# Attention's transposes ahead of the half products, its value products ahead of the scores, and one gate load earlier

## The chip, the cores and the metric

The kernel runs on one core of one Trainium2 chip. Its time is the device time of one execution in microseconds (us); the median of three runs of the kernel before is 1414.13 us (1413.67 to 1414.36). The engines are called PE (matrix products), DVE (vector), ACT (scalar functions and copies), POOL (elementwise) and SP (issues transfers). ACT issues some transfers too.

## The reference

One decoder block over 1024 tokens and 1024 channels, in float32:

```python
h = rmsnorm(x, norm_g)
proj = h @ w_in            # split in sb_q, sb_k, sb_v, sb_z, hg_q, hg_f, hg_i, hg_z, gate_logits
z = q @ k.T * d ** -0.5    # 8 heads of 128 channels; keys strictly before the query
w = exp(log_sigmoid(z) + sum of log_sigmoid(-z) over the keys between)   # stick-breaking weights
sb_o = w @ v
# HGRN2: f = lb + (1-lb) sigmoid(hg_f), a recurrent state per head, rmsnorm of its output
y = sigmoid(gate_sb) * ((sb_o * silu(sb_z)) @ w_sb_proj) \
  + sigmoid(gate_hg) * ((hg_o * silu(hg_z)) @ w_hg_proj)
out = rmsnorm(x + y @ w_out, final_norm_g)
```

## The kernel before, in words

**Products.** A float32 product is made of three products of rounded parts (high by high, low by high, high by low). The input projection works on pairs of panels of 128 columns, and each pair by seven smaller block products P1 to P7 (run in the order P1, P6, P7, P5, P2, P3, P4). `project` (line 1572) issues half of one block product at a time: six matmuls of 128x512. One pair is 14 such half products, and a head has four pairs (query/key, value/z, HGRN's query/forget, HGRN's input/z). The first two are the *first half* of the head, the other two its *second half*; in each half the half products are the 28 *points* u = 0 to 27. After the eight heads come eight pairs of gates, and then the projections of the two branches and the output projection.

**Attention rides on the second half.** Queries are treated in eight blocks of 128, j = 0 to 7. For block j, PE makes the scores (`scores`, line 1591), ACT makes two sigmoids of them into `beta` and `kappa` (`sigmoids`, line 793), DVE scans and multiplies them into the weights (`weigh`), PE transposes the weights tile by tile into the bank `turned` (`turn`, line 1607), ACT copies that bank into `wT` (`take_turned`, line 785), and PE multiplies `wT` with the values into the bank `attended` (`attend_sb`, line 1619; "values" below). Blocks 0 to 3 have one group of transposes each, blocks 4 to 7 have two, written (j, 0) with four tiles and (j, 1) with j - 3 tiles. There is one bank `turned` and one buffer `wT`, and `attended` holds four blocks of queries; `finish_sb` (line 805) copies it into `o_sb` after block 3 and after block 7.

**What sets the order.** Each engine has its own list, written out by hand, and runs it in that order. The tables at the top say at which point a piece stands: `QK_AT` for scores, `TURN_AT` for transposes and their copies, `PV_AT` for values, `FINISH_AT` for the copies of `attended`. The engines meet at semaphores. Three of their waits matter here:

```python
need(act, pv_done, 8 * h + j)            # take_turned: wT is free once the values of block j-1 are done
need(pe, wT_ready, TURNS * h + g)        # turn: turned is free once the group before has been copied
if j == 4: pe.wait_ge(sb_taken, 2 * h + 1)   # attend_sb: attended is free once finish_sb(h, 0) is done
```

ACT also splits the weights' high parts (`split`), and at point 13 runs three functions over 128x1024 for HGRN's forget gate (lines 895, 897 and 900, called the forget chain). SP loads weights and stores results in one list; a store that waits holds up all behind it.

Of the kernel before, what the change touches and what calls it, by code (L numbers as in the profile page):

```python
# [59 lines left out]
N_GATE_PAIRS = N_GATE_PANELS // 2  # L60
# [4 lines left out]


QK_AT = {0: 0, 2: 1, 4: 2, 6: 3, 8: 4, 11: 5, 14: 6, 17: 7}
TURN_AT = {3: (0, 0), 5: (1, 0), 7: (2, 0), 9: (3, 0), 12: (4, 0), 13: (4, 1), 15: (5, 0), 16: (5, 1),
           18: (6, 0), 19: (6, 1), 21: (7, 0), 22: (7, 1)}
PV_AT = {4: 0, 6: 1, 8: 2, 10: 3, 14: 4, 17: 5, 20: 6, 23: 7}  # L70
FINISH_AT = {10: 0, 23: 1}

HIGH_AT = {19: 0, 22: 1, 25: 2}
V_AT, I_AT = 1, 5
# [23 lines left out]
def turn_group(j, part):  # L98

    return j if j < 4 else 4 + 2 * (j - 4) + part  # L100


TURNS = 12


def score_banks(j):
# [5 lines left out]
def need(engine, semaphore, value):  # L112

    if isinstance(value, int) and value <= 0:
        return
    engine.wait_ge(semaphore, value)
# [9 lines left out]
def build(nc, x, norm_g, w_in, b_gate, lb_logits, hg_norm_g, w_sb, w_hg, w_out, final_g, out):  # L126
    ctx = ExitStack()
    with ctx:
# [298 lines left out]
        def _(sp):  # L427
# [35 lines left out]
            def store_hg(h):  # L463
                sp.wait_ge(hg_norm, h + 1)
                sp.dma_start(ohg_d[h], hq[:, :]).then_inc(hg_stored, 16)
# [15 lines left out]
            def store_gate(g, i):  # L481
                sp.wait_ge(gate_made[i], g + 1)
                sp.dma_start(gate_d[2 * g + i], gate_out[i][:, :]).then_inc(gate_stored[i], 16)
# [36 lines left out]
            load_gate_pair(3)  # L520
            store_gate(0, 0)
            store_gate(1, 1)
            store_hg(HEADS - 1)
            for g in range(2, N_GATE_PAIRS):
                if g + 2 < N_GATE_PAIRS:
                    load_gate_pair(g + 2)
                elif g + 2 == N_GATE_PAIRS:
                    for t in range(2):
                        load_panel(t, w_sb[0], t * P)
                store_gate(g - 1, 0)  # L530
                store_gate(g, 1)
# [152 lines left out]
        def _(act):  # L684
# [54 lines left out]
            for k in range(KT):  # L739
                g = KT + k  # L740
# [10 lines left out]
            def take_c11(n, dst):  # L751

                copy(halfs(dst, 0), pair_bank(n, P1)).then_inc(first_taken, 1)
# [82 lines left out]
            def high_part(h, i):  # L836
                hi, raw, made = ((qk_hi, scT, 1), (pair_hi, pair_raw, 2), (quad_hi, quad_raw, 4))[i]
                act.wait_ge(product_made, 4 * h + made)
                if i == 2:

                    act.wait_ge(wtr_done, TURNS * h + turn_group(6, 1) + 1)
                nc.scalar.activation(hi[:, :], raw[:, :], ACT.Copy, scale=float(P)).then_inc(part_hi, 1)
# [27 lines left out]
            def second_half(h):  # L870

                for u in range(POINTS):
                    pair, p = u // PAIR_POINTS + 2, u % PAIR_POINTS
                    n = 4 * h + pair
                    if u in TURN_AT and TURN_AT[u][1] == 0:
                        take_turned(h, *TURN_AT[u])
                    pair_point(pair, n, p)
                    if u == 9:
                        act.wait_ge(product_done, PRODUCTS * n + P2 + 1)
                        need(act, hg_stored, 16 * h)  # L880
                        take_c11(pair, hq)
                    if u == PAIR_POINTS + 9:
                        act.wait_ge(product_done, PRODUCTS * n + P2 + 1)
                        act.wait_ge(pv_done, 8 * h + 8)
                        take_c11(pair, turn_in)
                    if u == V_AT:
                        take_tokens(v_tok, 4 * h)
                        sigmoids(h, 0)
                    if u in TURN_AT and TURN_AT[u][1] == 1:
                        take_turned(h, *TURN_AT[u])  # L890
                    if QK_AT.get(u, 0) > 0:
                        sigmoids(h, QK_AT[u])
                    if u == 13:
                        act.wait_ge(block_taken, 5 * (4 * h + 2) + 4)
                        nc.scalar.activation(forget[:, :], forget[:, :], ACT.Sigmoid).then_inc(hf_sig, 1)
                        act.wait_ge(hf_sig, h + 1)
                        nc.scalar.activation(forget[:, :], forget[:, :], ACT.Identity, scale=one_m_lb[:, bass.ds(h, 1)],
                                             bias=lb[:, bass.ds(h, 1)]).then_inc(forget_ready, 1)
                        act.wait_ge(forget_ready, h + 1)
                        nc.scalar.activation(hk[:, :], forget[:, :], ACT.Identity, scale=-1.0, bias=1.0).then_inc(hk_ready, 1)  # L900
                    if u == 15:
                        act.wait_ge(block_taken, 5 * (4 * h + 2) + 5)
                        act.wait_ge(first_taken, 4 * h + 3)

                        need(act, hg_norm, h)
                        nc.scalar.activation(scT[:, :], hq[:, :], ACT.Sigmoid).then_inc(hq_sig, 1)
                    if u in FINISH_AT:
                        finish_sb(h, FINISH_AT[u])
                    if u in HIGH_AT:
                        high_part(h, HIGH_AT[u])  # L910
# [41 lines left out]
            for g in range(N_GATE_PAIRS):  # L952
# [3 lines left out]
                for p in range(PAIR_POINTS):  # L956
                    u = p + PAIR_POINTS * g
# [97 lines left out]
        def _(dve):  # L1055
# [154 lines left out]
            def prepare_quads(h):  # L1210
                even, odd = grow(1)
                multiply_totals(h, 1, even, odd)

                dve.wait_ge(wtr_done, TURNS * h + TURNS)
                for b in range(2):
# [314 lines left out]
        def _(pe):  # L1530
# [76 lines left out]
            def turn(h, j, part):  # L1607
                g = turn_group(j, part)
                pe.wait_ge(w_done, 8 * h + j + 1)
                if j == 0:  # L1610

                    pe.wait_ge(tok_ready, 4 * h + 2)
                need(pe, wT_ready, TURNS * h + g)
                n = (j + 1) * P
# [4 lines left out]
            def attend_sb(h, j):  # L1619
                pe.wait_ge(wT_ready, TURNS * h + turn_group(j, 1 if j >= 4 else 0) + 1)  # L1620
                if j == 0:
                    pe.wait_ge(tok_ready, 4 * h + 2)
                if j == 4:
                    pe.wait_ge(sb_taken, 2 * h + 1)
                for i in range(j + 1):
                    last = mm(tile(attended, j % 4), v_tok[:, i, :], wT[:, i, :], start=i == 0, stop=i == j)  # L1626
                last.then_inc(pv_done, 1)

            def attend_hg(a, u):
# [4 lines left out]
                if u == 0:  # L1634
# [3 lines left out]
                    pe.wait_ge(sb_taken, 2 * a + 2)  # L1638
                    pe.wait_ge(wT_ready, TURNS * a + TURNS)
                    sum_up(halfs(hb, 0), halfs(qk_hi, 0), halfs(qk_lo, 0))  # L1640
# [81 lines left out]
            def second_half(h):  # L1722
                for u in range(POINTS):
                    pair = u // PAIR_POINTS + 2
                    if u in TURN_AT and TURN_AT[u][1] == 0 and TURN_AT[u][0] >= 4:
                        turn(h, *TURN_AT[u])
                    project(pair, 4 * h + pair, u % PAIR_POINTS)
                    if u == V_AT:
                        turn_values(h)
                    if u in TURN_AT and not (TURN_AT[u][1] == 0 and TURN_AT[u][0] >= 4):  # L1730
                        turn(h, *TURN_AT[u])
                    if u in QK_AT:
                        scores(h, QK_AT[u])
                    if u in PV_AT:
                        attend_sb(h, PV_AT[u])


            for i in range(4):
# [112 lines left out]
```

## Time and profile before

| | |
|---|---|
| median of 3 runs | 1414.13 us (1413.67 to 1414.36) |
| the profiled execution's own time | 1411.06 us |
| its span, first to last instruction | 1409.3 us |
| PE busy | 1343.4 us, 95% |
| DVE busy | 935.4 us, 66% |
| POOL busy | 725.7 us, 51% |
| ACT busy | 584.6 us, 41% |
| PE in the chain that ended last | 75% |

An engine's busy share says how full it is, not whether it sets the end. A wait is the idle time of an engine just before an instruction, with what ended it. PE's matmuls overlap, so that a matmul of 0.39 us starts 0.23 us after the one before; lengths of pieces on PE are therefore read from start to start.

### The profile page before, as it was taken

The numbers are of one execution on the slowest core, as the hardware profiler recorded it, in microseconds if no ns is written. First come the engines' busy times: TensorE is split into PE (matmuls) and PEld (weight loads), VectorE is DVE, ScalarE is ACT, GpSimd is POOL, SyncE is SP. The second block draws the span as 40 slices with busy tenths as digits, with TensorE's granted clock in tenths as the row PEclk, the third lists the DMA queues.
The fourth block names the chain that finished last, engine by engine and source line by source line (L and its number), as shares of the span: only waits on it lengthen the run. The fifth ranks groups of instructions, "written<-read, shape, count | busy, mean of one in ns | idle before, by whom it ended". The sixth has DMA issues, their size and how long they took to land.

```text
span 1409.3 us, 23093 instructions
## 1 busy us (share of the span) xinstructions
PE 1343.4 (95%) x8408; PEld 1117.7 (79%) x8408; DVE 935.4 (66%) x1066; ACT 584.6 (41%) x966; POOL 725.7 (51%) x488
## 2 busy tenths in 40 slices
PE   5689999999999999999999999998989899999998
PEld 4568888888878878888888887887878778788886
DVE  4827976976886886797696698687635345545323
ACT  8326346345435625635634543562444422101131
POOL 6655754565555564475466555555568713323210
PEclk8799999999999999999999999999999999999999
DMA  5121121111121131112111121113454456434502
GB/s 150 30 75 31 61 73 47 62 31 60 60 63 60 31 91 60 31 62 75 45 62 31 60 74 49 60 31 105 155 189 135 150 207 192 138 100 124 194 31 104
DMA packets 134349, 119.41 MB, mean 85 GB/s; under 512 B 10096, under 2 KB 116592, under 8 KB 134256
## 3 DMA queue, kind: packets, MB, share of 16 engines
q1 hardware_dynamic: 125040, 92.84, 20.9%
q10 hardware_dynamic: 9216, 25.17, 5.2%
q8 instruction: 79, 1.29, 0.4%
q14 instruction: 14, 0.11, 0.0%
HBM read 88.63 MB, written 29.36 MB: 84 GB/s over the span
## 4 chain that ended last, share of the span: by engine, by line
PE 75%; DVE 8%; POOL 6%; issue 4%; ACT 3%; DMA 2%; ACTq 0%; SPq 0%; DVEq 0%; POOLq 0%
PE banks L1544 40%; PE banks L1796 11%; PE banks L1818 6%; PE banks L1626 5%; PE banks L1602 3%; POOL b_lo L596 3%; DVE scT L1291 2%; PE banks L1616 2%; POOL b_sum L596 2%; ACT b_hi L686 1%; PE banks L1685 1%; DVE hk L1059 1%; DMA w_raw<-in_w_in 1%; PE banks L1660 1%; PE banks L1687 1%
## 5 line engine op out<-in xcount | busy, mean ns | idle before, releaser
L1544 PE MATMUL banks<-a_hi,b_hi 128*128 128x512 f32 x1120 | 464.6, 415 | 32.8 <-DVE a_lo L1059 11.3
L1544 PE MATMUL banks<-a_hi,b_lo 128*128 128x512 f32 x1120 | 443.2, 396 | 0.0
L1544 PE MATMUL banks<-a_lo,b_hi 128*128 128x512 f32 x1120 | 442.3, 395 | 0.0
L596 POOL TENSOR_TENSOR b_lo<-w_raw,b_hi 128x512 fp32r<-128x512 f32 x108 | 167.6, 1563 | 247.0 <-ACT b_hi L686 247.0
L1544 PEld LDWEIGHTS banks<-a_hi,b_hi 128*128 128x128 f32 x1120 | 213.7, 191 | 77.7 <-issue 28.0
L596 POOL TENSOR_TENSOR b_lo<-b_sum,b_hi 128x512 fp32r<-128x512 f32 x120 | 173.5, 1446 | 164.4 <-ACT b_hi L686 164.4
L1544 PEld LDWEIGHTS banks<-a_hi,b_lo 128*128 128x128 f32 x1120 | 213.1, 190 | 47.9
L1544 PEld LDWEIGHTS banks<-a_lo,b_hi 128*128 128x128 f32 x1120 | 214.5, 191 | 37.5
L1161 DVE TENSOR_TENSOR_SCAN kappa<-kappa 128x128 f32<-128x128 f32 (+3 forms) x64 | 95.0, 1484 | 100.7 <-ACT kappa L803 100.7
L686 ACT ACTIVATE b_hi<-b_sum 128x512 fp32r<-128x512 f32 x120 | 75.6, 632 | 161.1 <-POOL b_sum L596 160.9
L670 POOL TENSOR_TENSOR w_lo<-w_raw,w_hi 128x1024 fp32r<-128x1024 f32 x20 | 55.7, 2787 | 142.3 <-ACT w_hi L686 142.3
L596 POOL TENSOR_TENSOR b_sum<-w_raw 128x512 f32<-128x512 f32 x72 | 108.3, 1505 | 1.4 <-PE banks L1544 1.4
L1059 DVE TENSOR_TENSOR u<-banks,u 128x512 f32<-128x512 f32 x81 | 55.5, 685 | 44.4 <-ACT u L686 43.7
L686 ACT ACTIVATE w_hi<-w_raw 128x1024 fp32r<-128x1024 f32 x20 | 21.0, 1060 | 148.1 <-DVE y_sum L1059 85.4
L686 ACT ACTIVATE wT<-banks 128x512 f32<-128x512 f32 (+2 forms) x96 | 47.5, 495 | 82.5 <-PE banks L1616 82.5
L1626 PEld LDWEIGHTS banks<-wT,v_tok 128*128 128x128 f32 x576 | 73.7, 191 | 3.7
L686 ACT ACTIVATE b_hi<-t 128x512 fp32r<-128x512 f32 x40 | 25.2, 630 | 122.7 <-POOL t L596 122.7
L1626 PE MATMUL banks<-wT,v_tok 128*128 128x128 f32 x576 | 74.5, 274 | 0.0
L596 POOL TENSOR_TENSOR b_lo<-t,b_hi 128x512 fp32r<-128x512 f32 x40 | 55.6, 1389 | 33.8 <-ACT b_hi L686 33.8
L1059 DVE TENSOR_TENSOR hq<-hq,forget 128x512 f32<-128x512 f32 (+1 forms) x64 | 59.8, 935 | 18.6 <-PE banks L1666 9.4
L1059 DVE TENSOR_TENSOR hk<-hk,forget 128x512 f32<-128x512 f32 x56 | 72.0, 1285 | 0.0
L1059 DVE TENSOR_TENSOR beta<-beta,kappa 128x128 f32<-128x128 f32 (+3 forms) x64 | 70.4, 1100 | 2.2
(194 smaller groups left out, 2507.5 us busy)
## 6 DMA issues: line engine op xcount, KB each, us to landing
w_raw<-in_w_in SPq DMA_DIRECT2D x72, 512.0 KB, 5.0
gate_d<-gate_out SPq DMA_DIRECT2D x16, 512.0 KB, 3.4
gate_in<-gate_d ACTq DMA_DIRECT2D x32, 256.0 KB, 2.7
x_tok<-in_x SPq DMA_DIRECT2D x8, 512.0 KB, 6.3
z_d<-z_out SPq DMA_DIRECT2D x8, 512.0 KB, 2.7
hz_d<-z_out SPq DMA_DIRECT2D x8, 512.0 KB, 2.7
osb_d<-o_sb SPq DMA_DIRECT2D x8, 512.0 KB, 6.0
ohg_d<-hq SPq DMA_DIRECT2D x8, 512.0 KB, 2.6
```

The costliest lines, as they stand in the source:

```text
L596: return nc.gpsimd.tensor_tensor(dst, a, b, op)
L670: nc.gpsimd.tensor_tensor(lo, w_raw[:, t % 2, :, :], hi.bitcast(F32), ALU.subtract).then_inc(panel_ready, 1)
L686: return nc.scalar.activation(dst, src, ACT.Copy)
L1059: return v.tensor_tensor(dst, a, b, op)
L1161: v.tensor_tensor_scan(back, back, back, 1.0, ALU.mult, ALU.min).then_inc(scan_done, 1)
L1291: v.reciprocal(quarter(scT, i), quarter(scT, i)).then_inc(recip_done, 1)
L1544: last = mm(bank, w[:, s, k, :], t[s][:, k, :], start=opens and k == 0 and z == 0, stop=k == QUAD - 1 and z == 2, skip_group_check=not opens)
L1602: last = mm(banks[:, bank + c, 0:m], tile(q, j), k[:, c * m:(c + 1) * m], start=z == 0, stop=z == 2)
L1616: last = nc.tensor.transpose(tile(turned, i % 4), beta[j % 2][:, S - n + i * P:S - n + (i + 1) * P], ident[:, :])
L1626: last = mm(tile(attended, j % 4), v_tok[:, i, :], wT[:, i, :], start=i == 0, stop=i == j)
L1796: last = mm(pj[b], w[:, c, k, :], halfs(o[k], b), start=k == 0 and z == 0, stop=k == KT - 1 and z == 2)
L1818: last = mm(dst, tile(y[k], i), w[:, first:first + n, k, :], start=k == 0 and z == 0, stop=k == KT - 1 and z == 2)
```

## The change

On PE every group of transposes stands ahead of the half product of its point, and in each point the values stand ahead of the scores. The groups of blocks 0 to 3 have their points one later, which together with the new place leaves them between the same two half products. The values of blocks 0 to 3 are done two points later (6, 8, 10, 12), and the first copy of `attended` at point 13. On ACT the copies follow the table. On SP the load of gate pair 4 and one store of gates are issued ahead of the store of the last HGRN head.

```diff
-TURN_AT = {3: (0, 0), 5: (1, 0), 7: (2, 0), 9: (3, 0), 12: (4, 0), 13: (4, 1), 15: (5, 0), 16: (5, 1),
+TURN_AT = {4: (0, 0), 6: (1, 0), 8: (2, 0), 10: (3, 0), 12: (4, 0), 13: (4, 1), 15: (5, 0), 16: (5, 1),
            18: (6, 0), 19: (6, 1), 21: (7, 0), 22: (7, 1)}
-PV_AT = {4: 0, 6: 1, 8: 2, 10: 3, 14: 4, 17: 5, 20: 6, 23: 7}
-FINISH_AT = {10: 0, 23: 1}
+PV_AT = {6: 0, 8: 1, 10: 2, 12: 3, 14: 4, 17: 5, 20: 6, 23: 7}
+FINISH_AT = {13: 0, 23: 1}

+def turned_first(j, part):
+
+    return True

             store_gate(0, 0)
             store_gate(1, 1)
+            load_gate_pair(4)
+            store_gate(1, 0)
             store_hg(HEADS - 1)
-            for g in range(2, N_GATE_PAIRS):
+            store_gate(2, 1)
+            for g in range(3, N_GATE_PAIRS):

# ACT, second half of a head
-                    if u in TURN_AT and TURN_AT[u][1] == 0:
+                    if u in TURN_AT and turned_first(*TURN_AT[u]):
                         take_turned(h, *TURN_AT[u])
                     pair_point(pair, n, p)
...
-                    if u in TURN_AT and TURN_AT[u][1] == 1:
+                    if u in TURN_AT and not turned_first(*TURN_AT[u]):
                         take_turned(h, *TURN_AT[u])

# PE, second half of a head
-                    if u in TURN_AT and TURN_AT[u][1] == 0 and TURN_AT[u][0] >= 4:
+                    if u in TURN_AT and turned_first(*TURN_AT[u]):
                         turn(h, *TURN_AT[u])
                     project(pair, 4 * h + pair, u % PAIR_POINTS)
                     if u == V_AT:
                         turn_values(h)
-                    if u in TURN_AT and not (TURN_AT[u][1] == 0 and TURN_AT[u][0] >= 4):
+
+                    if u in PV_AT:
+                        attend_sb(h, PV_AT[u])
+                    if u in TURN_AT and not turned_first(*TURN_AT[u]):
                         turn(h, *TURN_AT[u])
                     if u in QK_AT:
                         scores(h, QK_AT[u])
-                    if u in PV_AT:
-                        attend_sb(h, PV_AT[u])
```

PE in the loop over heads, around the transposes (4, 1), before. `beta` holds the weights, `ident` the identity, `a_hi`, `a_lo`, `b_hi` and `b_lo` the parts of the projection; what an instruction waits for stands in brackets.

```order
L1544 MATMUL banks<-a_hi_55,b_lo 128x512
L116 REGISTER_ALU [waits w_done]
L1616 MATMUL banks<-ident,beta_93 128x128 [waits wT_ready]
L1550 ISA
L1544 MATMUL banks<-a_hi_49,b_hi 128x512 [waits w_ready]
```

The same place after the change (its lines are numbered eight higher):

```order
L1552 MATMUL banks<-a_hi_55,b_lo 128x512
L1634 MATMUL banks<-wT,v_tok 128x128 [waits wT_ready]
L1634 MATMUL banks<-wT,v_tok 128x128 x3
L121 REGISTER_ALU [waits w_done]
L1624 MATMUL banks<-ident,beta_93 128x128 [waits wT_ready]
L1552 MATMUL banks<-a_hi_55,b_hi 128x512
```

The transposes (4, 1) stood behind the half product of point 13; now they stand ahead of it, and right behind the values of block 3.

PE in the loop over heads, the end of point 14, before: scores of block 6, values of block 4, transposes (5, 0).

```order
L1602 MATMUL banks<-k_hi,q_lo 128x448
L1620 REGISTER_ALU
L1624 REGISTER_ALU [waits wT_ready]
L1626 MATMUL banks<-wT,v_tok 128x128 [waits sb_taken]
L1626 MATMUL banks<-wT,v_tok 128x128 x4
L1616 MATMUL banks<-ident,beta_94 128x128 [waits wT_ready,w_done]
L1616 MATMUL banks<-ident,beta_94 128x128 x3
L1544 MATMUL banks<-a_hi_49,b_hi 128x512
```

After the change, the start of the same pieces:

```order
L1552 MATMUL banks<-a_hi_49,b_lo 128x512
L1628 REGISTER_ALU
L1632 REGISTER_ALU [waits wT_ready]
L1634 MATMUL banks<-wT,v_tok 128x128 [waits sb_taken]
L1634 MATMUL banks<-wT,v_tok 128x128 x4
L1606 REGISTER_ALU
L1610 MATMUL banks<-k_hi,q_hi 128x448 [waits sig_done]
```

The values of block 4, which wait for the copy of `attended`, stand ahead of the scores of block 6, and nothing but the scores lies between these values and the transposes (5, 0).

ACT in the loop over heads, around the first copy of `attended` into `o_sb`, before:

```order
L686 ACTIVATE b_hi<-b_sum 128x512 [waits product_done]
L686 ACTIVATE o_sb<-banks 128x512 [waits pv_done]
L686 ACTIVATE b_hi<-w_raw 128x512 [waits product_done,w_loaded]
L795 REGISTER_ALU
L802 ACTIVATE beta_94<-banks 128x768 [waits qk_done]
```

After the change, the place where it stands now:

```order
L694 ACTIVATE wT<-banks 128x128 [waits pv_done,wtr_done]
L902 REGISTER_ALU
L903 ACTIVATE forget<-forget 128x1024 [waits block_taken]
L904 REGISTER_ALU
L905 ISA [waits hf_sig]
L905 ACTIVATE forget<-forget,lb,one_m_lb 128x1024
L908 ACTIVATE hk<-forget 128x1024 [waits forget_ready]
L694 ACTIVATE o_sb<-banks 128x512 [waits pv_done]
L803 REGISTER_ALU
L810 ACTIVATE beta_93<-banks 128x896 [waits qk_done]
```

The copy moved from point 10 to point 13, behind the copy of (4, 1) and the three instructions of the forget chain. DVE and POOL have the same lists as before.

## Rows read from the trace of the kernel before

**Rows 1.** The page: busy time and share of the span, instructions.

```profile
PE 1343.4 (95%) x8408; PEld 1117.7 (79%) x8408; DVE 935.4 (66%) x1066; ACT 584.6 (41%) x966; POOL 725.7 (51%) x488
```

**Rows 2.** Waits of PE: us in total, times, longest.

```profile
PE banks L1544 <- DVE gate_out L1059: 10.2, 3, 5.0
```

**Rows 3.** Timeline of PE, last head: start us, length us, instruction, [idle before].

```profile
913.40 1.05 PE L1626 MATMUL banks<-wT,v_tok 128*128 128x128 f32 x8
914.21 0.48 PE L1544 MATMUL banks<-a_hi,b_hi 128*128 128x512 f32 x1
...
916.84 0.60 PE L1616 MATMUL banks<-ident,beta 128*128 128x128 f32 x4
917.20 0.48 PE L1544 MATMUL banks<-a_hi,b_hi 128*128 128x512 f32 x1
...
918.67 0.40 PE L1544 MATMUL banks<-a_hi,b_hi 128*128 128x512 f32 x1
...
920.05 0.27 PE L1616 MATMUL banks<-ident,beta 128*128 128x128 f32 x1
...
930.28 1.50 PE L1626 MATMUL banks<-wT,v_tok 128*128 128x128 f32 x12
```

**Rows 4.** Timeline of ACT, the same stretch.

```profile
914.49 0.60 ACT L686 ACTIVATE o_sb<-banks 128x512 f32<-128x512 f32 x1 [0.16 <-PE banks L1626]
...
918.44 0.60 ACT L686 ACTIVATE wT<-banks 128x512 f32<-128x512 f32 x1
918.92 0.64 ACT L686 ACTIVATE b_hi<-w_raw 128x512 fp32r<-128x512 f32 x1
920.36 0.28 ACT L686 ACTIVATE wT<-banks 128x128 f32<-128x128 f32 x1 [0.80 <-PE banks L1616]
920.54 1.05 ACT L895 ACTIVATE forget<-forget 128x1024 f32<-128x1024 f32 x1
...
923.97 0.90 ACT L802 ACTIVATE beta<-banks 128x896 f32<-128x896 f32 x1
...
925.57 0.60 ACT L686 ACTIVATE wT<-banks 128x512 f32<-128x512 f32 x1
...
930.48 1.02 ACT L802 ACTIVATE beta<-banks 128x1024 f32<-128x1024 f32 x1 [2.08 <-PE banks L1602]
...
932.31 0.60 ACT L686 ACTIVATE wT<-banks 128x512 f32<-128x512 f32 x1
```

**Rows 5.** Timeline of DVE and PE, last head, block 0.

```profile
898.27 0.29 DVE L1059 TENSOR_TENSOR beta<-beta,kappa 128x128 f32<-128x128 f32 x1
898.69 0.32 PE L1616 MATMUL banks<-ident,beta 128*128 128x128 f32 x1 [1.20 <-DVE beta L1059]
898.81 0.49 PE L1544 MATMUL banks<-a_hi,b_hi 128*128 128x512 f32 x1
```

**Rows 6.** Timelines of SP, ACT, DVE and PE, gate pairs 2 and 3.

```profile
1016.67 0.34 SPq L465 DMA_DIRECT2D ohg_d<-hq  x1
1020.40 3.06 SPq L483 DMA_DIRECT2D gate_d<-gate_out  x1
1028.86 0.69 ACT L921 ACTIVATE gate_out<-banks,bg 128x512 f32<-128x512 f32 x1 [4.30 <-DMA gate_d<-gate_out]
1037.31 0.69 DVE L1059 TENSOR_TENSOR u<-banks,u 128x512 f32<-128x512 f32 x1 [7.82 <-ACT u L686]
1043.90 0.68 DVE L1059 TENSOR_TENSOR gate_out<-banks,u 128x512 f32<-128x512 f32 x1
1044.73 0.76 PE L1544 MATMUL banks<-a_hi,b_hi 128*128 128x512 f32 x1 [3.57 <-DVE gate_out L1059]
1049.98 0.53 PE L1544 MATMUL banks<-a_hi,b_hi 128*128 128x512 f32 x1
```

**Rows 7.** Timeline of PE, the first matmul after two waits.

```profile
32.96 0.64 PE L1544 MATMUL banks<-a_hi,b_hi 128*128 128x512 f32 x1 [2.53 <-DVE a_lo L1071]
...
972.16 0.47 PE L1544 MATMUL banks<-a_hi,b_hi 128*128 128x512 f32 x1 [1.58 <-DVE gate_out L1059]
```

## The prediction, made before the changed kernel was run

> **What bounds the kernel now.** I read the page first: PE is busy for 1343.4 of 1409.3 us [rows 1]. So anything that makes PE wait is paid in full, and the other engines matter only where PE ends up waiting for them. Next come PE's own waits. In the loop over heads they are few; each head has one of 1.20 us ahead of its first transpose, for the weights of block 0 [rows 5]. At the gates there are three, 10.2 us together [rows 2]. Then I read the timelines of PE and ACT side by side in the last head, at points 10 to 18, since the change moves only things that these two hand to each other. All eight heads run the same lists, so one head is worked out and taken eight times.
>
> The lengths I need, start to start on PE: values of block 3, 914.21 - 913.40 = 0.81; four transposes 0.36; a half product 1.47 behind transposes and 1.38 behind another half product [rows 3]. From the start of the values of block 3 to the copy of `attended` on ACT 1.09 (914.49 against 913.40) [rows 3, 4]. From the end of another engine's write to PE's next start 0.13 (898.27 + 0.29 to 898.69) [rows 5]. From the end of a block's scores (where the values begin, 930.28) to its first sigmoid 0.20 [rows 3, 4].
>
> **What moves and costs nothing.** The transposes of blocks 0 to 3 stay between the same half products. Their copies now wait for values that come one half product later; but ACT waits there for the next scores anyway, and they end about when the copy is done. The number of matmuls is the same. The values now stand ahead of scores instead of half products. No row shows that neighbour. The nearest is the half product, 0.09 longer behind a float32 piece; for eight groups of values in eight heads that bounds it by 5.8 us either way. I take 0, since every group of values still has one such successor.
>
> **First new wait, transposes (4, 1), point 13.** They need `turned` free, so the copy of (4, 0). That copy needs `wT` free, so the values of block 3, which ran at point 10 and now run directly ahead of (4, 1). ACT can start 1.09 after the values' start, copies for 0.60 (as at 918.44 [rows 4]), and PE starts 0.13 later: 1.82, where PE would have gone on after 0.81. That is 1.01 us. Everything on PE behind it waits, the half product of point 13 too.
>
> **Second, values of block 4, point 14.** They wait until `attended` is copied. This copy stood at 914.49 [rows 4], right after its values; now it is behind the forget chain. In the new order call the values of block 3 time 0. PE does (4, 1) at 1.82 and, with 0.12 for the transpose [rows 5] and 1.47 + 1.38 for two half products, wants the values of block 4 at 4.79. ACT starts the copy of (4, 0) at 1.09, the split 0.48 later (918.44 to 918.92) for 0.64, ends 2.21; the copy of (4, 1) takes 0.18 until the chain starts (920.36 to 920.54), the chain 3.43 (920.54 to 923.97), the copy of `attended` 0.60 and the way to PE 0.13: 6.55 [rows 4]. That is 1.76 us. Scores of block 6 and, through them, sigmoids and DVE's weights stand behind this wait; that block 6 then comes later for DVE costs nothing more as long as DVE keeps its distance to PE, which is late by the same wait.
>
> **Third, transposes (5, 1), point 16.** Before, the scores ended with values and a second half product between them and (5, 1). Now, from the end of the scores of block 6: first sigmoid 0.20, both 1.60 (923.97 to 925.57), copy of (5, 0) 0.60, 0.13: 2.53. PE has only four transposes and one half product to do, 1.83. That is 0.70 us.
>
> **Fourth, transposes (6, 1), point 19.** The same behind the scores of block 7, whose sigmoids take 1.83 (930.48 to 932.31) [rows 4]: 2.76 - 1.83 = 0.93 us. For (7, 1) no scores come in between, and the copy (0.60) hides under 1.83.
>
> Restarts: after a wait the first transpose took 0.12 [rows 5]; I take 0.1 for each of the four. Per head 1.01 + 1.76 + 0.70 + 0.93 + 0.4 = 4.8 us, for eight heads 38.4 us. All of it is on PE, and no other row shows slack that gives it back.
>
> **Gates.** SP held the store of gates behind the last HGRN head's store (1016.67), then issued a load and only at 1020.40 the gates' store, which landed when ACT went on at 1028.86 after 4.30 us [rows 6]. ACT's lateness went over POOL and back to DVE, which waited 7.82 us at 1037.31, and its block of gates at 1043.90 kept PE waiting 3.57 us. After that wait PE ran at half speed: two half products, twelve matmuls, went from 1044.73 to 1049.98, 5.25 us, where they take 2.76 at full speed [rows 3, 6]. In the new order neither the HGRN store nor a load issued behind it stands ahead of this store. It was ready when SP came to it, so it goes by 1016.67 at the latest, 3.7 us earlier. With the same flight of 8.46 us it lands by 1025.1, where ACT's wait began at 1024.56: at most 0.6 of the 4.30 us is left, and PE's 3.57 us are covered. Gain 3.57 + 2.49 = 6.1 us; 0 if the store lands as late as before. The other large wait, 5.0 us [rows 2], lies after the part that is changed; I leave it.
>
> A rule of the Trainium skill speaks against this part: DMA: Bandwidth & Descriptors, section Issuing engines are not separate DMA queues, says that transfers share the same sixteen engines and interleave whoever issued them, so a load moved ahead could slow the store. The trace agrees that flights stretch: this one took 8.46 us. By the rule alone the gain would be 0, by the row 6.1.
>
> **Sum.** 38.4 - 6.1 = +32.3 us. The profiled execution took 1411.06 us (span 1409.3), 3.07 below the median of the runs. 1411.06 + 32.3 = 1443.4, and on the median 1414.13 + 32.3 = 1446.4 us.
>
> **Rivals.**
> *The clock falls too.* After a wait of 1.58 us the first matmul took 0.47 us, full speed; after one of 2.53 us 0.64, half speed [rows 7]. The second wait is 1.6 to 1.8 us and has another 4 us ahead of it. For it: the wait lies between the two rows, with others close by. Against it: it is nearer to the one at full speed. Were the clock at 1.2 instead of 2.4 GHz behind it each time, at 2.49 us each as above: 8 x 2.49 = 19.9, 1466.3 us. The Trainium skill (TensorE: Matmul & The Clock Gate, section HAM oscillation — how this bites in real kernels) says that bursts of matmuls with waits between them can throttle the clock again in each round; by it the time would be these 1466.3 us. The trace shows such falls only behind the longer waits.
>
> *Only the first two waits are real.* The third and fourth stand on small differences (0.70, 0.93) of sums of four terms. If ACT's second sigmoid and copy overlap better, there remain 8 x (1.01 + 1.76 + 0.2) = 23.8, less 6.1: +17.7, 1431.8 us. Against it: these terms are start-to-start distances, so overlap is in them already.
>
> *The store does not land earlier.* Then 1414.13 + 38.4 = 1452.5 us. Against it, the 3.7 us above.
>
> *Faster.* The mechanism is the gate stage: its 6.1 us outweigh the heads', if the waits stay below 0.76 us per head, which is where this decides. That takes that the copy of `attended` is not late (PE would have to be held by something else at point 14) and the first wait is nearly hidden. Price with no wait at all: 1408.0 us. For it: today PE passes all these places without a wait. Against it: the order of ACT, in which the forget chain alone is 3.43 us against 2.85 of PE's work.
>
> *It does nothing*, gain and waits in balance: 1414 us. It needs the same smallness.
>
> **Chances.** Forecast 0.50, clock 0.18, two waits only 0.16, store late 0.06, faster 0.06, nothing 0.04. Faster and slower begin at 0.2%, 2.8 us, about what a measurement of this kernel can tell from no change. Slower holds the first four, 0.90. The forecast's own range, from restarts of 0 and the 5.8 us bound, is 1437 to 1453. The whole range goes down to just below the two-waits case and up to the clock case, 1430 to 1466; outside stay faster and nothing (0.10) and some of the clock case.
>
> **What would show it.** In the profile after: PE waits for ACT `wT` before the transposes of line 1624, three per head (24), some 0.6 to 0.9 us each, and for ACT `o_sb` before the values of line 1634, eight of about 1.6 us; each head is longer by 4.8 us. The shown waits are shorter than my prices, since PE's last matmul still runs into them. At the gates neither ACT's 4.30 nor PE's 3.57 us is left, and the granted clock stays full there. I am wrong if the heads keep their length, if the clock in the heads falls, or if ACT makes the `o_sb` copy ahead of PE's need.

## The result and the profile after

The changed kernel takes 1445.86 us (median of 4 runs, 1445.31 to 1447.65). The kernel before took 1413.9 us beside it (4 runs). The ratio is 1.0229, with a 95% interval of 1.0216 to 1.0242: slower by 32 us, where +32.3 was forecast. The profiled execution took 1446.02 us, with a span of 1444.3, so between the two profiled executions the difference is 35.0 us; the ledger below is made against these 35.0.

The page of the changed kernel, the row that answers to [rows 1]:

```profile
PE 1353.0 (94%) x8408; PEld 1116.5 (77%) x8408; DVE 943.9 (65%) x1066; ACT 581.4 (40%) x966; POOL 736.0 (51%) x488
```

PE does the same 8408 matmuls, and most of the 35 us is not in its busy time. Its waits (us in total, times, longest):

```profile
PE banks L1624 <- ACT wT L694: 18.1, 32, 0.8
PE banks L1624 <- DVE beta L1067: 13.6, 8, 5.2
PE banks L1634 <- ACT o_sb L694: 12.1, 8, 1.5
PE banks L1552 <- DVE gate_out L1067: 7.6, 3, 4.2
```

The row for `beta` stood there before, with the same numbers. New are the first and the third, and their counts are the news: 8 waits for `o_sb`, one per head as forecast, and 32 for `wT`, four per head and not three. The `gate_out` row, 7.6 us, answers to 10.2 of [rows 2].

The timeline of PE in the last head of the changed kernel (start us, length us, instruction, [idle before]). These rows answer to [rows 3]:

```profile
951.21 0.34 PE L1610 MATMUL banks<-k_hi,q_lo 128*128 128x384 f32 x1
951.87 0.66 PE L1624 MATMUL banks<-ident,beta 128*128 128x128 f32 x4 [0.33 <-ACT wT L694]
...
953.75 1.05 PE L1634 MATMUL banks<-wT,v_tok 128*128 128x128 f32 x8
...
955.55 0.33 PE L1624 MATMUL banks<-ident,beta 128*128 128x128 f32 x1 [0.75 <-ACT wT L694]
...
958.24 0.39 PE L1552 MATMUL banks<-a_hi,b_lo 128*128 128x512 f32 x1
960.15 1.38 PE L1634 MATMUL banks<-wT,v_tok 128*128 128x128 f32 x10 [1.52 <-ACT o_sb L694]
...
962.48 0.36 PE L1610 MATMUL banks<-k_hi,q_lo 128*128 128x448 f32 x1
962.68 0.60 PE L1624 MATMUL banks<-ident,beta 128*128 128x128 f32 x4
...
965.15 0.44 PE L1624 MATMUL banks<-ident,beta 128*128 128x128 f32 x2 [0.47 <-ACT wT L694]
...
971.02 0.60 PE L1624 MATMUL banks<-ident,beta 128*128 128x128 f32 x4
...
973.70 0.55 PE L1624 MATMUL banks<-ident,beta 128*128 128x128 f32 x3 [0.70 <-ACT wT L694]
```

The same stretch on ACT, which answers to [rows 4]:

```profile
950.22 0.64 ACT L694 ACTIVATE b_hi<-t 128x512 fp32r<-128x512 f32 x1 [3.60 <-POOL t L604]
950.75 0.58 ACT L694 ACTIVATE hq<-banks 128x512 f32<-128x512 f32 x1
951.23 0.59 ACT L694 ACTIVATE wT<-banks 128x512 f32<-128x512 f32 x1
...
954.90 0.60 ACT L694 ACTIVATE wT<-banks 128x512 f32<-128x512 f32 x1 [0.64 <-PE banks L1634]
...
956.09 1.05 ACT L903 ACTIVATE forget<-forget 128x1024 f32<-128x1024 f32 x1
...
959.52 0.58 ACT L694 ACTIVATE o_sb<-banks 128x512 f32<-128x512 f32 x1
```

The `o_sb` copy ran at once behind its values before; now it is behind the forget chain, ends at 960.10, and the values of block 4 start 0.05 later on PE. The copy of (4, 0) starts 1.15 us behind the start of block 3's values (954.90 against 953.75), where 1.09 was forecast.

A wait is priced from start to start: what PE took between two pieces, less what it takes without a wait. The table sets these prices against the forecast's terms.

| wait of each head | forecast | measured | from the rows above |
|---|---|---|---|
| (4, 1), point 13 | 1.01 | 0.99 | 955.55 - 953.75 - 0.81 |
| values of block 4, point 14 | 1.76 | 1.68 | 960.15 - (958.24 + 0.23) |
| (5, 1), point 16 | 0.70 | 0.64 | 965.15 - 962.68 - 1.83 |
| (6, 1), point 19 | 0.93 | 0.85 | 973.70 - 971.02 - 1.83 |
| (4, 0), point 12 | none | 0.49 | 951.87 - (951.21 + 0.17) |
| restarts | 0.4 | 0.2 | what is left of 4.86 |

A head lasts 119.02 us from one first group of transposes to the next ((934.09 - 219.98) / 6, from the second head to the last), where it lasted 114.16 before ((898.69 - 213.71) / 6): +4.86 us, against 4.8 forecast. So the sum of a head came out, with one wait more in it and less for restarts. The rows are, of the changed kernel and then of the kernel before:

```profile
219.98 0.32 PE L1624 MATMUL banks<-ident,beta 128*128 128x128 f32 x1 [1.20 <-DVE beta L1067]
...
934.09 0.32 PE L1624 MATMUL banks<-ident,beta 128*128 128x128 f32 x1 [1.20 <-DVE beta L1067]
```

```profile
213.71 0.32 PE L1616 MATMUL banks<-ident,beta 128*128 128x128 f32 x1 [1.20 <-DVE beta L1059]
```

Here 0.23 us is the distance of two matmuls of a half product, 0.17 that of two of these scores (950.22 to 950.39), and 0.81 and 1.83 are the forecast's own lengths.

At the gates, rows from the timelines of SP (first two), ACT, DVE and PE of the changed kernel, which answer to [rows 6]:

```profile
1052.06 0.34 SPq L488 DMA_DIRECT2D gate_d<-gate_out  x1
1055.03 0.36 SPq L470 DMA_DIRECT2D ohg_d<-hq  x1
...
1062.83 0.67 ACT L929 ACTIVATE gate_out<-banks,bg 128x512 f32<-128x512 f32 x1
...
1071.28 0.69 DVE L1067 TENSOR_TENSOR u<-banks,u 128x512 f32<-128x512 f32 x1 [5.44 <-ACT u L694]
...
1099.81 0.47 PE L1552 MATMUL banks<-a_hi,b_hi 128*128 128x512 f32 x1 [1.83 <-DVE gate_out L1067]
...
1100.71 0.63 PE L1552 MATMUL banks<-a_hi,b_hi 128*128 128x512 f32 x1
...
1103.27 0.63 PE L1552 MATMUL banks<-a_hi,b_hi 128*128 128x512 f32 x1
...
1162.97 0.76 PE L1552 MATMUL banks<-a_hi,b_hi 128*128 128x512 f32 x1 [4.17 <-DVE gate_out L1067]
```

The gates' store is issued ahead of the HGRN store, ACT goes on at 1062.83 with no wait in its row (4.30 us before), and PE's wait of 3.57 us has gone, with the half speed behind it. But there is a wait of 1.83 us at 1099.81 that stood nowhere before. DVE's `u`, 1037.31 before and 1071.28 now, is later by 33.97 us, where PE enters this stage 38.37 us later: DVE's chain came forward by 4.4 us only. PE, freed of 6.1, ran up to it and waited there.

Behind this new wait the clock fell as well. From 1100.71 to 1103.69 PE's matmuls start 0.43 us apart instead of 0.23, and the granted clock of 1100.3 to 1103.7 is 0.52. That cost PE 1.6 us, but it is not in the total: the last large wait, which ends when DVE is done, took it up (4.17 us against 5.02 before). Behind that wait PE is later by 34.05 (1162.97 against 1128.92), so the stage gave back 4.3 us.

The ledger of the 35.0 us: eight heads 8 x 4.86 = 38.9; start-up 0.4; the first head 1.0 more, most of it half speed behind its first wait for `beta`; behind the last head -1.9; gates -4.3; more half speed behind the last large wait +0.95. That is 35.0 (38.9 + 0.4 + 1.0 - 1.9 - 4.3 + 0.95 = 35.05). The -1.9 are two waits of PE for DVE that are gone. They stood in the kernel before as:

```profile
959.07 0.50 PE L1631 MATMUL banks<-quad_hi,mean_w 128*128 128x512 f32 x1 [1.22 <-DVE scT L1059]
...
980.81 0.70 PE L1660 MATMUL banks<-hq,hk 128*32 128x32 f32 x32 [0.69 <-DVE hk L1059]
```

The first of them is gone in the three kernels in which PE waits ahead of (5, 1) and (6, 1), and it stands, with 1.22 to 1.30 us, in all the others, which fits PE having lost that time already when it comes there. For the second there is no such pattern. It is gone also with SP's order alone, where the heads are as before, so why it went is not shown.

### The profile page after: what moved, and what is told of

It reads as the page before. It is cut to its first block, busy times and chain, and to the rows that moved or that the text cites. A ratio compares the mean times of both kernels' runs of the same rounds, so it can differ in the third digit from the quotient of the medians.

```text
span 1444.3 us, 23065 instructions
## 1 busy us (share of the span) xinstructions
PE 1353.0 (94%) x8408; PEld 1116.5 (77%) x8408; DVE 943.9 (65%) x1066; ACT 581.4 (40%) x966; POOL 736.0 (51%) x488
## 4 chain that ended last, share of the span: by engine, by line
PE 38%; issue 24%; POOL 17%; DMA 9%; ACT 7%; DVE 4%; SPq 1%; POOLq 1%; ACTq 0%; DVEq 0%
PE banks L1552 14%; PE banks L1805 11%; POOL b_sum L604 8%; DMA w_raw<-in_w_in 8%; POOL b_lo L604 7%; PE banks L1827 6%; PE banks L1634 4%; POOL t L604 2%; PE banks L1610 2%; PE banks L1624 1%; ACT b_hi L694 1%; ACT kappa L811 1%; ACT wT L694 1%; SPq L446 1%; ACT forget L905 1%
## 5 line engine op out<-in xcount | busy, mean ns | idle before, releaser
L604 POOL TENSOR_TENSOR b_lo<-b_sum,b_hi 128x512 fp32r<-128x512 f32 x120 | 169.2, 1410 | 173.2 <-ACT b_hi L694 173.2
L1169 DVE TENSOR_TENSOR_SCAN kappa<-kappa 128x128 f32<-128x128 f32 (+3 forms) x64 | 99.6, 1556 | 126.2 <-ACT kappa L811 126.2
L604 POOL TENSOR_TENSOR b_sum<-w_raw 128x512 f32<-128x512 f32 x72 | 115.0, 1598 | 2.3 <-PE banks L1552 2.3
L1067 DVE TENSOR_TENSOR beta<-beta,kappa 128x128 f32<-128x128 f32 (+3 forms) x64 | 77.6, 1213 | 2.2
L1624 PE MATMUL banks<-ident,beta 128*128 128x128 f32 x288 | 49.3, 280 | 31.7 <-ACT wT L694 18.1
L1624 PEld LDWEIGHTS banks<-ident,beta 128*128 128x128 f32 x288 | 34.7, 140 | 51.8 <-ACT wT L694 25.3
```

The source lines that it names most:

```text
L604: return nc.gpsimd.tensor_tensor(dst, a, b, op)
L1067: return v.tensor_tensor(dst, a, b, op)
L1169: v.tensor_tensor_scan(back, back, back, 1.0, ALU.mult, ALU.min).then_inc(scan_done, 1)
L1624: last = nc.tensor.transpose(tile(turned, i % 4), beta[j % 2][:, S - n + i * P:S - n + (i + 1) * P], ident[:, :])
```

## The experiments

My theory was that each of the four forecast waits exists by itself, priced by who is queued ahead of ACT's copy, and that the gates' part is a separate gain. The rivals were that the new order costs in itself (restarts, another neighbour), that the waits hide one another, and that the clock has a part in it. Each kernel is timed beside the kernel before on the same chip, and differences between experiments are taken from their ratios or medians of the same kind.

### The two parts apart

The changed kernel with SP's old order, and the kernel before with SP's new order. The edit of the first (the second is its reverse, on the kernel before):

```diff
-            load_gate_pair(4)
-            store_gate(1, 0)
             store_hg(HEADS - 1)
-            store_gate(2, 1)
-            for g in range(3, N_GATE_PAIRS):
+            for g in range(2, N_GATE_PAIRS):
```

> The changed order in the heads, with SP's list of gates as before. Theory (four handovers cost the heads 4.9 us each, the gates gave 4.3 back): 1413.9 + 39 - 2 for two small waits behind the last head = about 1451; in the profile PE waits 3.57 us again for DVE's gate_out, ACT 4.3 us for the store. Rival (the gate part gave nothing, the heads cost 32 us): about 1446, like the changed kernel.

> The kernel before with only SP's new list. Theory: ACT's wait of 4.3 us goes, and as ACT, POOL and DVE move up by no more than that, PE gains 4.3 us and not the 6.1 of the forecast: 1409.6, with a new wait of PE of about 1.8 us two gate pairs later. By the forecast's step: 1407.8, no such wait. Rival (SP's order is hidden anyway): 1413.9.

The heads alone: 1451.14 us (1449.91 to 1451.26), ratio 1.0262 [1.0246, 1.0278]. SP's order alone: 1407.81 us (1406.62 to 1409.8), ratio 0.9958 [0.9944, 0.9972], that is 5.9 us faster, between 4.0 and 7.9. The parts add up: 1.0262 less 0.0042 is 1.0220, and 1.0229 was measured. In the first kernel PE's large wait at the gates is back at its old size:

```profile
1081.59 0.76 PE L1549 MATMUL banks<-a_hi,b_hi 128*128 128x512 f32 x1 [3.59 <-DVE gate_out L1064]
```

and in the second the wait that took its place shows without any change to the heads:

```profile
1060.10 0.47 PE L1547 MATMUL banks<-a_hi,b_hi 128*128 128x512 f32 x1 [1.84 <-DVE gate_out L1062]
```

So this second wait belongs to the gates' part. Here the matmuls behind it start 0.23 us apart, at full speed, where the changed kernel fell to half speed behind 1.83 us in the same place. Whether the gates' part is worth the 4.3 us of the profiles or the 6.1 of the forecast can't be told from the timed runs: 5.9 with its interval holds both. Three pairs of profiles agree on the smaller figure. From the entry of the stage to the start behind the last large wait, the new order saves 4.3 us (changed kernel against the kernel before), 4.2 (SP's order alone against the kernel before) and 4.1 (changed kernel against the heads alone).

### The copy of `attended` ahead of the forget chain

The changed kernel, with ACT's `finish_sb(h, 0)` ahead of the forget chain of point 13:

```diff
+                    if u in FINISH_AT and FINISH_AT[u] == 0:
+                        finish_sb(h, 0)
                     if u == 13:
                         act.wait_ge(block_taken, 5 * (4 * h + 2) + 4)
...
-                    if u in FINISH_AT:
-                        finish_sb(h, FINISH_AT[u])
+                    if u in FINISH_AT and FINISH_AT[u] == 1:
+                        finish_sb(h, 1)
```

> The changed kernel, with the first copy of attended put ahead of ACT's forget chain (both at point 13). Theory: the wait of the values of block 4 for o_sb (1.5 us shown, 1.7 priced) goes and the other waits stay: 8 x 1.7 = 13 us less than the changed kernel, about 1432. Rival (the four waits share one cause, ACT being late by the whole): the wait moves on to the transposes (5, 1) and (6, 1) and the time stays above 1441.

1432.93 us (1431.92 to 1433.84), ratio 1.0135 [1.0119, 1.0150], so 13 us less than the changed kernel. PE has no wait for `o_sb` left, and the others are as they were:

```profile
PE banks L1626 <- ACT wT L694: 18.0, 32, 0.8
```

Only the forget chain changed places with the copy, so it is the chain ahead of the copy, in ACT's list, that causes the second wait, and nothing took its place.

### Second groups behind their half products again

The changed kernel, first with all four second groups moved back, then with two of them:

```diff
 def turned_first(j, part):
 
-    return True
+    return part == 0
```

> The changed kernel, with the second groups of transposes (4,1), (5,1), (6,1), (7,1) behind their half products again. The waits of (4,1), (5,1) and (6,1) go, 8 x 2.6 us. If the waits simply add, 1446 - 21 = 1425. Theory: they do not, since ACT's forget chain now starts after the later (4,1) while PE no longer loses 1 us ahead of the values of block 4: copy of (4,1) can start 2.6 us after the start of the values of block 3, chain 3.43, copy 0.60, 0.13 make 6.9, PE wants them at 3.8: this wait is 3.2 us instead of 1.7, and the time 1446 - 8 x (4.65 - 3.2) = 1434. If a wait of about 3 us brings the clock down each time, another 13 to 20 us: 1447 to 1454.

```diff
 def turned_first(j, part):
 
-    return True
+    return not (part == 1 and j in (5, 6))
```

> The changed kernel with only the groups (5,1) and (6,1) behind their half products again. If the waits add up, this takes away the two waits of 0.70 and 0.55 us (0.64 + 0.85 us from start to start) of each head and leaves the o_sb wait of 1.5 us as it is: 1445.9 - 8 x 1.5 = 1434, 1432 to 1436. If they do not add (as when all second groups go behind and the o_sb wait grew to 2.9 us with the clock at half behind it): 1440 or more, and the o_sb wait longer than 1.5 us.

The first: 1451.7 us (1448.91 to 1452.0), ratio 1.0267 [1.0251, 1.0282]. Three waits were taken out and the kernel became slower than the changed one. That is the case with the clock down, 1447 to 1454, and not the 1434 of the theory. The second: 1434.21 us (1431.66 to 1435.81), ratio 1.0150 [1.0132, 1.0167], 11.2 us less by the ratios, where 12 was expected. Its waits of PE:

```profile
PE banks L1634 <- ACT o_sb L694: 12.2, 8, 1.5
...
PE banks L1624 <- ACT wT L694: 8.6, 16, 0.8
```

Against those of the first, with rows of its last head:

```profile
PE banks L1634 <- ACT o_sb L694: 23.0, 8, 2.9
...
PE banks L1624 <- ACT wT L694: 2.6, 8, 0.3
...
955.07 1.05 PE L1634 MATMUL banks<-wT,v_tok 128*128 128x128 f32 x8
...
958.60 0.40 PE L1552 MATMUL banks<-a_hi,b_lo 128*128 128x512 f32 x1
961.88 2.36 PE L1634 MATMUL banks<-wT,v_tok 128*128 128x128 f32 x10 [2.88 <-ACT o_sb L694]
963.89 0.72 PE L1610 MATMUL banks<-k_hi,q_hi 128*128 128x448 f32 x1
...
965.83 0.37 PE L1610 MATMUL banks<-k_hi,q_lo 128*128 128x448 f32 x1
```

The waits of (5, 1) and (6, 1) add, since nothing behind them makes up for them. The wait of (4, 1) doesn't: the `o_sb` wait comes right behind it and ends when ACT's chain ends, so the time that PE wins ahead of it is waited there. The values of block 4 start 6.40 us behind those of block 3 in the changed kernel (960.15 - 953.75), and 6.81 here (961.88 - 955.07), where the chain also starts later. Without the first, the second is 3.05 us instead of 1.68 (961.88 less 958.60 + 0.23, where PE had been ready). And now the clock takes part: the ten matmuls of the values last 2.36 us instead of 1.38, and the values and scores behind the wait took 3.95 us from start to start where the changed kernel takes 2.33 (960.15 to 962.48), 1.62 us more in each head. The bill of a head: -2.48 for three waits, +1.37 for the longer one, +1.62 for the clock, +0.51; measured 119.40 against 119.02 us. TensorE: Matmul & The Clock Gate of the Trainium skill (section HAM oscillation — how this bites in real kernels) tells of bursts of matmuls with a wait in each round and a throttled start behind each. This kernel's trace agrees in the throttled start behind each of its eight waits (2.31 to 2.51 us for the values), though a round is here a whole head and no short burst; that of the changed kernel, with waits of 1.49 to 1.52 us in the same place, shows none of it.

### Both remedies

The changed kernel with both edits above (the `o_sb` copy first, all second groups behind):

> The changed kernel with both remedies: the ScalarE copy of the first half's output (finish 0) ahead of the forget chain of point 13, and the second groups of transposes behind their half products again. My theory (the cost is nothing but PE's waits for ScalarE's copies) says that the two remedies together take away the o_sb wait and the waits of (4,1), (5,1), (6,1) and (7,1); only that ahead of (4,0), 0.33 us (about 0.5 from start to start), stays in each head, and the gates keep their gain of 4 to 6 us: 1413.9 - 4 to 6 + 0 to 4 = 1408 to 1414, about 1411. No o_sb group among PE's waits, and wT under 5 us in all. Rival (the order in itself costs, by restarts and the clock, beside the waits): over 1420.

1413.47 us (1412.5 to 1415.12, 12 runs), ratio 1.0012 [1.0003, 1.0020]. The 32 us are gone, but the kernel is no faster than the one before, though it has the gates' gain: against the kernel before with SP's new order (0.9958) this is still 0.54%, 7.6 us, more. Its waits of PE and a head's length (114.99 us, from 214.34 to 904.27) say where:

```profile
PE banks L1626 <- ACT wT L694: 2.5, 8, 0.3
...
214.34 0.32 PE L1626 MATMUL banks<-ident,beta 128*128 128x128 f32 x1 [1.20 <-DVE beta L1069]
...
904.27 0.32 PE L1626 MATMUL banks<-ident,beta 128*128 128x128 f32 x1 [1.20 <-DVE beta L1069]
```

A head is 0.83 us longer than before. Some 0.5 of that is the wait ahead of (4, 0), and 0.3 is left for the order in itself. So the theory that only waits cost was nearly right, and its rival, at over 1420, falls. But 1413.47 lies at the upper end of the 1408 to 1414 that was expected, and by the ratio, which allows for the kernel before having taken 1412.11 beside it, just above them (1.0012 x 1413.9 = 1415.6): this wait and the rest cost 6.6 us together.

### Values ahead of scores, and nothing else

The kernel before, with the values ahead of the scores in each point:

```diff
+                    if u in PV_AT:
+                        attend_sb(h, PV_AT[u])
                     if u in QK_AT:
                         scores(h, QK_AT[u])
-                    if u in PV_AT:
-                        attend_sb(h, PV_AT[u])
```

> The kernel before with the values ahead of the scores at every point where both stand, and nothing else. Theory: the values' groups come one group of scores (about 1.8 us) earlier to the weights' copies of ScalarE, which in the kernel before are done more than 2 us ahead for blocks 0 to 3; block 4's values then may wait for their last copies. Expected 1412 to 1418 (no wait over 0.5 us a head). Rival (a group of scores between the transposes and the values is what covers ScalarE's copy): a new wait of 0.7 us or more for wT in each head, 1419 or more.

1412.26 us (1410.21 to 1414.34, 10 runs), ratio 1.0000 [0.9991, 1.0009]. There is no wait for `wT` and none for `o_sb`. The forecast had bounded the new neighbour of the values by 5.8 us either way and taken 0; it is 0, within 1.3 us, for the five groups of values in a head that this edit moves. In the changed kernel only four of the eight groups stand at a point with scores.

### Where the fifth wait comes from

In the rows of ACT above, the copy of (3, 0) starts at 951.23, behind a split that waited 3.60 us for POOL and behind the copy into `hq`. In the kernel before it stood ahead of both. The kernel with both remedies, and block 3's transposes and copy one point earlier:

```diff
-TURN_AT = {4: (0, 0), 6: (1, 0), 8: (2, 0), 10: (3, 0), 12: (4, 0), ...
+TURN_AT = {4: (0, 0), 6: (1, 0), 8: (2, 0), 9: (3, 0), 12: (4, 0), ...
```

> The changed kernel with both remedies, and block 3's transposes at point 9 instead of 10 (ahead of the half product, as all first groups there). It asks where the fifth wait of each head, 0.33 us ahead of transposes (4,0), comes from. Theory: ScalarE's copy of (3,0) had moved from point 9 to 10, and so behind the split and the copy into hq of point 9; that split waits 3.60 us for GpSimd's t and starts at 950.22, the copy only at 951.23. Back at point 9 the copy runs ahead of that split and the wait goes, about 0.5 us a head: 1413.5 - 4 = 1409.5, 1407 to 1412, and no wT group among PE's waits. Rival (the copy waits for the values of block 2 or for VectorE, and not in ScalarE's queue): the wT wait of 0.3 us stays in each head, 1412 to 1415, or a new wait for VectorE's weights of block 3 stands at point 9.

1416.39 us (1414.61 to 1418.22, 8 runs), ratio 1.0022 [1.0012, 1.0033]. It did not get faster, and lies outside both ranges that were expected. The wait ahead of (4, 0) is gone, but the same wait now stands ahead of (3, 0):

```profile
916.09 0.66 PE L1626 MATMUL banks<-ident,beta 128*128 128x128 f32 x4 [0.35 <-ACT wT L694]
...
922.57 0.60 PE L1626 MATMUL banks<-ident,beta 128*128 128x128 f32 x4
```

and ACT's timeline shows that the copy of (2, 0), which (3, 0) needs, is itself behind a split that waited for POOL:

```profile
915.03 0.63 ACT L694 ACTIVATE b_hi<-b_sum 128x512 fp32r<-128x512 f32 x1 [2.67 <-POOL b_sum L604]
915.57 0.47 ACT L694 ACTIVATE wT<-banks 128x384 f32<-128x384 f32 x1
```

So the theory was right about the place, and its sum was wrong: I had not followed the next group. Both kernels have heads of 115 us (114.93 and 114.99). The 0.1% between their ratios can't be told from no difference, as their intervals overlap.

### A faster kernel

The wait of 1.20 us in each head [rows 5] was untouched by the change. The kernel before with SP's new order, and with block 0's transposes and values one point later:

```diff
-TURN_AT = {3: (0, 0), 5: (1, 0), 7: (2, 0), ...
+TURN_AT = {4: (0, 0), 5: (1, 0), 7: (2, 0), ...
-PV_AT = {4: 0, 6: 1, 8: 2, 10: 3, ...
+PV_AT = {5: 0, 6: 1, 8: 2, 10: 3, ...
```

> The kernel before with the gates' transfers of the changed kernel, and only block 0's transposes one point later (3 to 4) and its values one point later (4 to 5). In the kernel before PE waits 1.20 us in each head for VectorE ahead of block 0's transposes (5.2 us in all-first head among the 8 waits for beta, 13.6 us in all). Theory: one point later the weights are there, the wait goes: 1407.8 - 8 x 1.2 = 1398, 1394 to 1402 with what the first head's long wait and its clock give. Rival (the wait only moves to a later group, since VectorE's chain of the same head is the bound there): 1405 to 1409, and a new wait of about 1 us for VectorE's weights or for ScalarE's copies at points 4 to 8.

1396.18 us (1395.54 to 1398.27), ratio 0.9891 [0.9875, 0.9906]: 16 us faster than the kernel before and, by the ratios, 48 us faster than the changed one. Only the first head still waits for `beta`, and the last head's transposes stand without a wait:

```profile
98.13 0.47 PE L1619 MATMUL banks<-ident,beta 128*128 128x128 f32 x1 [3.85 <-DVE beta L1062]
...
888.74 0.32 PE L1619 MATMUL banks<-ident,beta 128*128 128x128 f32 x1
```

A head is 112.61 us ((888.74 - 213.06) / 6) instead of 114.16: 1.55 us less for a wait shown as 1.20. Of this 1.36 is the wait from start to start (last section); the other 0.2 was not followed further. No new wait of PE for ACT appears, so the rival falls.

## Why the prediction was right, and where it was not

**PE bounds, and waits are paid in full.** Right for the wait for `o_sb`, 13 us by the experiment (8 x 1.68 = 13.4), and for (5, 1) and (6, 1), 11 us (8 x 1.49 = 11.9). Not so for (4, 1): taken out together with those two, it came back as a longer wait for `o_sb`. It was not taken out alone.

**The four waits.** Right in place, releaser and size, each within 0.1 us. The experiments show the cause of the second (the chain ahead of the copy) and that the third and fourth are independent of it. That the first waits for the copy of (4, 0), and this for the values of block 3, rests on the rows alone: the copy ends at 955.50 and PE starts at 955.55. Where they were out, they were out downwards, by 0.02 to 0.08 us each, 0.24 us per head in all.

**"What moves and costs nothing."** This step failed in part. It said that the copies of blocks 0 to 3 wait for values one half product later, but ACT waits there anyway. They also moved past a split and a copy into `hq` in ACT's own list, and that split waits for POOL. The copy of (3, 0) came too late for (4, 0): the fifth wait, 0.49 us a head, 3.9 us in all. The neighbour, in the same step, is worth nothing, as forecast.

**Restarts.** 0.4 taken, 0.2 left over in the sum. With the 0.24 that the four waits were too large, this made up for the fifth wait; the sum per head, 4.8 against 4.86, is better than its terms.

**"No other row shows slack that gives it back."** Wrong by 1.9 us: two waits for DVE behind the last head, which the forecast had not looked at, went.

**Gates.** The steps from the store to ACT's wait and to PE's 3.57 us held, and PE ran at full speed in that place. The term of 6.1 us took PE's lateness as the whole account. DVE's chain came forward by 4.4 us only, and PE met it again at 1099.81, so three pairs of profiles show 4.1 to 4.3 us. The timed part alone, 5.9 us [4.0, 7.9], leaves both sizes open. That the granted clock stays full at the gates, the sign the forecast gave, did not hold either: it fell behind the new wait. And the 2.49 us for half speed behind a wait of 3.6 us is the figure of one trace. With the heads alone the wait of 3.59 us stood in the same place, and half speed behind it lasted seven matmuls, not twelve.

**The clock.** The rival of 1466.3 us did not come: behind all eight waits of 1.5 us the values last 1.35 to 1.38 us, full speed. With 2.86 to 2.88 us in the same place they last 2.31 to 2.51, so the rival's mechanism is real in this kernel and was near. The clock did add about 1.95 us that I had nowhere: 1.0 in the first head and 0.95 behind the last large wait, at waits that were there before. It fell also behind the new wait of 1.83 us, for 1.6 us more, which the last large wait took up.

**The total.** That 32.3 us were forecast and 32.0 measured is partly luck. Between the two profiled executions, on which the terms are read, it is 35.0: the profiled execution before was 3 us below its median, that of the changed kernel was not. By terms, the heads cost 38.9 and not 38.4, the gates gave 4.3 and not 6.1, the clock and the start-up added 2.35, and 1.9 came back.

**The other rivals.** "Only the first two waits" falls with the rows of (5, 1) and (6, 1) and with the experiment that took them out. "The store does not land earlier" falls with SP's order alone, at 0.9958. "Faster" needed under 0.76 us of waits per head; there were 4.65.

## What to carry to other kernels

When instructions are moved in hand-written lists, take each copy that another engine waits for and read what now stands ahead of it in its own engine's queue, including what that instruction itself waits for: here the forget chain cost 13 us, and a split waiting for POOL cost 4. Waits in a row on the bounding engine don't add where the later one ends at a fixed event: taking out the first only lengthens the second, and a longer wait may bring the clock down with it. And look at the waits that a change leaves alone: taking away the 1.20 us per head that nobody had touched gained 9.5 us by the ratios (0.9958 less 0.9891), where the gates' part gained 5.9.

## What the runs showed of the hardware

A wait as the profile shows it is less than its price. The wait of 1.20 us [rows 5] was 1.36 from start to start (898.69 less 897.10 + 0.23, from this row of the kernel before), one of 1.52 was 1.68, and one of 0.33 was 0.49: 0.16 us more each time. For the other waits of PE in this document it is 0.15 to 0.24 us more (0.70 shown and 0.85 paid, 0.75 and 0.99).

```profile
897.10 0.39 PE L1544 MATMUL banks<-a_hi,b_lo 128*128 128x512 f32 x1
```

How long half speed lasts behind a wait did not follow from the wait's length. The kernel before, and then the changed one:

```profile
1128.92 0.77 PE L1544 MATMUL banks<-a_hi,b_hi 128*128 128x512 f32 x1 [5.02 <-DVE gate_out L1059]
...
1132.05 0.47 PE L1544 MATMUL banks<-a_lo,b_hi 128*128 128x512 f32 x1
```

```profile
1168.23 0.61 PE L1552 MATMUL banks<-a_hi,b_hi 128*128 128x512 f32 x1
```

Behind 5.02 us the matmuls started 0.43 us apart until 1132.05, for 3.1 us; behind the 4.17 us at 1162.97 until 1168.23, for 5.3 us. Behind the first head's wait for `beta` it was 2.7 us before (5.17 us of wait, half speed from 98.43 to 101.14) and 4.7 us after (5.20 us, 98.86 to 103.60). Nor does the wait's length alone decide whether the clock falls: it fell behind 1.83 us in the changed kernel and did not behind 1.84 us in the same place with SP's order alone. What decides this the runs don't show.
